# A GpSimd split of weight chunks, issued as two instructions of 512 and four of 256 columns instead of two of 1024

**Profiler page.** One profiled execution on the slowest core, in us unless ns is written; L12 is line 12 of the kernel. 1 busy time (PEld: TensorE's weight loads), 2 busy tenths in 40 slices (PEclk: granted clock), 3 DMA queues, 4 the chain that ended last, 5 costly groups with the idle time before them and its releaser, 6 DMA issues.

```text
span 2020.0 us, 25249 instructions
## 1 busy us (share of the span) xinstructions
PE 1947.8 (96%) x8772; PEld 1563.7 (77%) x8772; DVE 1048.7 (52%) x1588; ACT 447.2 (22%) x762; POOL 1183.6 (59%) x907
## 2 busy tenths in 40 slices
PE   7999999999999999998999999999997899999998
PEld 6787868888888877655888888886775588888886
DVE  5566257766646353557666663234857563232222
ACT  3302342112110022432221111012116421111100
POOL 3653325878877956223688787743550157666673
PEclk7999999999999999998999999999999999999999
DMA  7432223555555422111355553321210023232232
GB/s 298 167 125 73 94 94 104 188 187 203 188 200 179 156 91 83 42 42 46 133 201 193 194 188 127 104 95 63 84 63 22 11 84 104 93 101 97 95 113 73
DMA packets 67518, 242.25 MB, mean 120 GB/s; under 512 B 7642, under 2 KB 8026, under 8 KB 67458
## 3 DMA queue, kind: packets, MB, share of 16 engines
q1 hardware_dynamic: 65536, 237.01, 34.2%
q10 hardware_dynamic: 1922, 4.40, 0.6%
HBM read 239.28 MB, written 2.10 MB: 119 GB/s over the span
## 4 chain that ended last, share of the span: by engine, by line
PE 89%; DVE 4%; ACT 3%; issue 2%; DMA 1%; POOL 1%; SPq 0%; DVEq 0%; ACTq 0%; POOLq 0%
PE gemm L443 24%; PE gemm L445 23%; PE gemm L444 23%; PE gemm L470 2%; PE gemm L472 2%; PE gemm L471 2%; DMA w_raw<-wstream 1%; PE mix L646 1%; PE mix L443 1%; PE gemm L799 1%; PE mix L444 1%; PE mix L445 1%; PE mix L952 1%; PE gemm L813 1%; PE mix L554 1%
## 5 line engine op out<-in xcount | busy, mean ns | idle before, releaser
L427 POOL TENSOR_TENSOR w_lo<-w_raw,w_hi 128x1024 fp32r<-128x1024 f32 x302 | 741.1, 2454 | 25.2
L443 PE MATMUL gemm<-h_hi,w_hi 128*128 128x512 f32 x1616 | 635.4, 393 | 14.3 <-DVE h_lo L1123 6.4
L444 PE MATMUL gemm<-h_lo,w_hi 128*128 128x512 f32 x1616 | 631.1, 391 | 0.0
L445 PE MATMUL gemm<-h_hi,w_lo 128*128 128x512 f32 x1616 | 631.0, 390 | 0.0
L424 POOL TENSOR_TENSOR pool_gate<-pool_gate 128x1 f32<-128x1 f32 x298 | 104.2, 350 | 764.6 <-PE gemm L445 619.7
L443 PEld LDWEIGHTS gemm<-h_hi,w_hi 128*128 128x128 f32 x1616 | 305.0, 189 | 83.9 <-issue 13.4
L425 POOL TENSOR_SCALAR w_hi<-w_raw 128x1024 fp32r<-128x1024 f32 x302 | 351.1, 1163 | 18.4 <-DMA w_raw<-wstream 18.4
L445 PEld LDWEIGHTS gemm<-h_hi,w_lo 128*128 128x128 f32 x1616 | 304.7, 189 | 64.0
L444 PEld LDWEIGHTS gemm<-h_lo,w_hi 128*128 128x128 f32 x1616 | 305.2, 189 | 62.7
L1017 DVE CUSTOM_DVE_ANT_0 ada_raw<-ada_raw,c_act 128x1024 f32<-128x1024 f32 x128 | 219.4, 1730 | 106.2 <-DMA ada_raw<-adastream 106.2
L445 PE MATMUL gemm<-p_hi,w_lo 128*128 128x512 f32 x528 | 205.4, 389 | 0.0
(11 more groups left out here) (323 smaller groups left out, 1999.9 us busy)
## 6 DMA issues: line engine op xcount, KB each, us to landing
w_raw<-wstream SPq DMA_DIRECT2D x302, 512.0 KB, 3.5
ada_raw<-adastream SPq DMA_DIRECT2D x128, 512.0 KB, 4.3
a_early<-adastream SPq DMA_DIRECT2D x8, 1024.0 KB, 13.2
out<-x_res SPq DMA_DIRECT2D x8, 256.0 KB, 2.2
x_res<-x_in SPq DMA_DIRECT2D x2, 512.0 KB, 6.4
c_act<-c_in ACTq DMA_DIRECT2D x2, 512.0 KB, 7.2
x_res<-x_in ACTq DMA_DIRECT2D x2, 512.0 KB, 9.0
b_dist<-const_in ACTq DMA_DIRECT2D x1, 512.0 KB
```

Of the source, the lines that this page charges most:

```text
L427: pool.tensor_tensor(wlo[s][:], raw[:, u % RAW, :], whi[s][:].bitcast(F32), ALU.subtract).then_inc(w_split, 1)
L443: pe.matmul(out_ap, w_h, r_h, start=first, stop=False)
L444: pe.matmul(out_ap, w_h, r_l, start=False, stop=False)
L445: return pe.matmul(out_ap, w_l, r_h, start=False, stop=last)
```

**Timings so far.**

| | before |
|---|---|
| median of 3 runs (lowest to highest) | 2023.2 us (2022.12 to 2024.82) |
| profiled execution: its own time | 2021.82 us |
| profiled execution: span | 2020.0 us |
| PE (TensorE matmul) busy | 1947.8 us (96%) |
| POOL (GpSimd) busy | 1183.6 us (59%), 907 instructions |
| DVE (VectorE) busy | 1048.7 us (52%) |
| chain that ended last, by engine | PE 89%, DVE 4%, ACT 3%, issue 2%, DMA 1%, POOL 1% |

**Task.**

```python
def first_block(x, c, ...):
    for layer in range(DEPTH):                  # 2 layers
        mod = jnp.matmul(cs, ada_w[layer]) + ada_b[layer]
        h = modulate(x, norm_mix_g[layer], sh_m, sc_m)
        y = even_mixer(h, ...) if layer % 2 == 0 else odd_mixer(h, ...)
        x = x + g_m * y
        h = modulate(x, norm_ffn_g[layer], sh_f, sc_f)
        x = x + g_f * conv_glu_ffn(h, ...)      # h @ w_in, conv, gelu * gate, @ w_out
    return rmsnorm(x, final_g)

def second_block(x, c, ...):                    # 1 layer
    proj = h @ w_in[l]
    ...                                         # two kinds of attention
    x = x + ga1 * (mixed @ w_out[l])
    gate, up = jnp.split(h2 @ w_gu[l], 2, axis=-1)
    x = x + ga2 * ((jax.nn.silu(gate) * up) @ w_down[l])
```

**Modification.** GpSimd writes the upper part in two pieces of 512 columns and the lower part in four pieces of 256. The signals are given by the last piece of each part, and the wait between the parts stays.

```diff
-                pool.tensor_scalar(whi[s][:], raw[:, u % RAW, :], 1.0, 0.0, ALU.mult, ALU.add).then_inc(w_hi_done, 1)
+                for q in (slice(0, 512), slice(512, 1024)):
+                    ins = pool.tensor_scalar(whi[s][:, q], raw[:, u % RAW, q], 1.0, 0.0, ALU.mult, ALU.add)
+                ins.then_inc(w_hi_done, 1)
                 pool.wait_ge(w_hi_done, n + 1)
-                pool.tensor_tensor(wlo[s][:], raw[:, u % RAW, :], whi[s][:].bitcast(F32), ALU.subtract).then_inc(w_split, 1)
+                for q in (slice(0, 256), slice(256, 512), slice(512, 768), slice(768, 1024)):
+                    ins = pool.tensor_tensor(wlo[s][:, q], raw[:, u % RAW, q], whi[s][:, q].bitcast(F32), ALU.subtract)
+                ins.then_inc(w_split, 1)
```

**Outcome.** About level: a run takes 0.49% more time than it did.

| | before | after |
|---|---|---|
| median | 2023.25 us (6 runs, 2018.84 to 2024.82) | 2033.07 us (6 runs, 2029.3 to 2035.82) |
| ratio after to before | | 1.0049, 95% interval 1.0038 to 1.006 |
| profiled execution: own time, span | 2021.82 us, 2020.0 us | 2033.47 us, 2031.6 us |

A forecast was written before the change was run, and what follows sets the result against it. The prediction took TensorE to bound the kernel, its matmuls busy for 96% of the span. Its terms, -1.0 us (VectorE in sooner) and +0.4 us (added instructions), summed to some -0.6 us: 2022.6 us, range 2019.0 to 2028.0.

The forecast's parts named there:

- TensorE bounds the kernel, and the split is off its path nearly everywhere: Whole span: TensorE's matmuls busy for 96%, waiting for GpSimd's split once; a chunk's 24 matmuls take over 5 us.
- An added instruction costs about 0.1 us, 0.4 us a chunk, 120 us of busy time: GpSimd's split, every chunk: four added instructions, each estimated at half the 0.20 us of a one-column instruction.
- Only chunks near the start are on the path, and that costs 0.4 us: Near the start, where no lead exists yet: the chunk that TensorE waited for gives perhaps 0.4 us more.
- one wait of 1.7 us: TensorE's only wait for GpSimd's split over the whole span, read from the profile of the kernel before.
- VectorE gets in sooner, which wins 1 us at the start: At the start, shorter pieces let VectorE in sooner; about 1 us of TensorE's 6.4 us waits for h_lo won.
- The strongest way to slower: First down projection: lead of 3.1 us gone within four chunks, time near 2031 us; slower by over 0.2% given 0.18.
- The price of 0.8 us a chunk: First down projection, once the lead is gone: TensorE waits some 0.8 us or more per chunk for about ten chunks.

**Why the prediction was wrong.**

The change made the kernel 9.8 us slower (ratio 1.0049, interval 1.0038 to 1.006); no measurable change was forecast, at 2022.6 us, and 2033.07 us lies outside the range of 2019.0 to 2028.0 us. The main cause is the time that four more GpSimd instructions add to each chunk: 0.56 us with VectorE idle, 0.82 us on average. GpSimd then falls behind in the first 140 us and again in the first down projection; TensorE waits for it there, and in the mixer for VectorE's chain, which GpSimd's late splits hold up. Behind two of these waits the granted clock fell to about half, from 70 to 74 us and from 142 to 149 us, which by the clocks of these stretches cost an estimated 5.1 us, more than the waits themselves. With the pieces in chunks 0 to 35 alone the kernel took 5.9 us more, with the pieces in all later chunks alone 2.7 us more. With four one-column pieces ahead of otherwise whole parts, the same number of added instructions, it took 14.5 us more.

- *TensorE bounds the kernel, and the split is off its path nearly everywhere.* Right for most of the span: between 700 us and the end the kernel after loses nothing. Of the early stretch it was wrong.
- *An added instruction costs about 0.1 us, 0.4 us a chunk, 120 us of busy time.* Too small: 0.14 us, 0.56 us a chunk (3.50 to 4.06 us for chunk 4, the one that TensorE waits for near 68 us), and 249 us in all. Some 169 us of that are the fixed cost (302 times 0.56); the remaining 80 us stand where GpSimd's instructions ran beside VectorE's and lasted longer (a lower part of 2.8 us took 4.78 us there). The forecast had no term for these in its sum.
- *Only chunks near the start are on the path, and that costs 0.4 us.* This is the step that failed. The chunk that TensorE waits for near 68 us took 0.57 us longer (1.75 to 2.32 us), near the forecast. But the granted clock fell to 0.55 to 0.60 behind it, until 74 us, and the sum had no term for the clock: from this wait to the even mixer's start the change loses 1.6 us more. With this one chunk in pieces and all others whole, the first residual (the first output tile added to `x_res`, at 304.6 us in the kernel before) came 3.8 us later in the trace, though the median time rose by only 1.9 us, within the noise. And GpSimd was busy until 136 us, where it had caught up at 110 us, so it ran beside VectorE's chain of the scan: TensorE waited 1.99 and not 0.76 us there, and from 142 us the clock stayed near half until 149 us, an estimated 3.4 us. In place of the 0.4 us the trace shows 8.2 us lost before the first residual. A lead that is still being built up is on the path, too, whatever the list of waits says about its size; the one that the forecast read off, one wait of 1.7 us, showed only where the lead was zero.
- *VectorE gets in sooner, which wins 1 us at the start.* Wrong in sign, and so the other term that failed: TensorE's waits for `h_lo` at the start grew from 6.4 to 7.6 us, the first normalised tile starts at 33.3 us and not 32.3 us, and the chunk 4 split 1.2 us later. VectorE did get shorter waits (the sum of squares, L1302 before, fell from 2.28 to 0.84 us a time), but it gained nothing on the path: in the stretch of the first of these the last residual was as late (8.2 us) as the first. At the start GpSimd's third chunk ended at 30.7 us and not 28.0 us, so it now ran beside the reductions at 28.7 to 31.7 us, which took 1.41 and 1.73 us in place of 1.26 and 1.28.
- *The strongest way to slower: the lead of 3.1 us in the first down projection is used up.* This did come: over three chunks GpSimd fell back by 4.2 us (a split that ended at 630.90 us ended at 639.69 us, the third behind it at 658.97 and not 645.94 us), then three waits, 2.2 us, and 3.5 us lost in all. The price of 0.8 us a chunk was near the waits of 0.65 to 0.89 us, but there were three of them and not ten. A loss of 3.5 us alone would have left the time inside the range.

What stays open: how much of the loss comes from the fixed cost of the instructions and how much from VectorE's turn at every border, since each added instruction brings both. Nor is it settled when exactly a wait brings the clock down: waits of 2.31, 2.32 and 2.37 us near 68 us were followed by it in three traces and one of 2.25 us in a fourth, with another layout of the buffers; one of 2.32 us there was not, and one of 1.7 us near 139 us was.

**What to carry to other kernels.**

Before an off-path engine is given more instructions, count the time per unit of work that it adds and look for stretches in which that engine shows no idle time: there it is catching up, and each added part of a microsecond delays the moment from which it is harmless. In this kernel 0.56 us a chunk looked small beside 5.4 us of matmuls, but GpSimd was busy almost without a pause for 45 us (64 to 109 us) before the change and for 70 us (65 to 136 us) after it. Where two engines hold each other up, as GpSimd and VectorE do here, smaller pieces shorten the waits of the one (2.28 to 0.84 us) and lengthen the work of the other; ask which of the two has someone waiting for it.

**What was not expected of the hardware.**

- A buffer of five floats a partition, declared and never used, shifted the buffers declared behind it and slowed all large matmuls by 3%: 431 and not 443 starts in 100 us at a granted clock of 1.00, and 2069.98 us (one run) in place of 2024.4 us. What about their new places matters was not tried. An edit that adds a buffer needs a control with the buffer alone.
- Cutting a GpSimd instruction of 1024 columns into shorter ones costs 0.14 us for each added one: the upper part in two pieces takes 1.20 us (1.06 whole), the lower in four about 2.8 us (2.4 whole), with VectorE idle.
- A wait of TensorE of about 2 us can cost more than itself. With one chunk's split 0.6 us longer, the granted clock fell to 0.50 in 70 to 72 us. It followed in four of the five traces with a wait of 2.25 to 2.37 us near 68 us, and in none of the three with a wait of 1.69 to 1.75 us there.
